# Where GpSimd issues the last weight casts, how the small vectors arrive, and three reorderings inside a tile

**Profiler page.** One profiled execution on the slowest core, in us unless ns is written; L12 is line 12 of the kernel. 1 busy time (PEld: TensorE's weight loads), 2 busy tenths in 40 slices (PEclk: granted clock), 3 DMA queues, 4 the chain that ended last, 5 costly groups with the idle time before them and its releaser, 6 DMA issues.

```text
span 2777.1 us, 41232 instructions; the slowest of 8 cores (2770.6 to 2777.1 us)
## 1 busy us (share of the span) xinstructions
PE 2523.8 (91%) x14675; PEld 1388.8 (50%) x14800; DVE 1275.2 (46%) x2196; ACT 1295.8 (47%) x2580; POOL 213.6 (8%) x252
## 2 busy tenths in 40 slices
PE   2888849699999999999999999999999999999997
PEld 1444424345545555555555555555554555555553
DVE  2566404244534544544445445354453454454443
ACT  3675433145445446435535534534544544543532
POOL 2331001001001000100100100100100100000010
PEclk9999969799999999999999999999999999999999
DMA  9999999974564564554555556456456447456343
GB/s 177 158 205 134 214 143 211 172 249 158 178 241 152 182 221 166 196 200 177 194 191 197 181 190 214 163 193 228 143 191 224 163 167 250 153 187 218 141 169 135
DMA packets 114707, 515.58 MB, mean 186 GB/s; under 512 B 9169, under 2 KB 48155, under 8 KB 66516
## 3 DMA queue, kind: packets, MB, share of 16 engines
q1 hardware_dynamic: 65998, 442.71, 46.3%
q0 software_dynamic: 48368, 69.97, 16.3%
q10 hardware_dynamic: 150, 0.26, 0.0%
HBM read 534.11 MB, written 55.61 MB: 212 GB/s over the span
## 4 chain that ended last, share of the span: by engine, by line
PE 75%; issue 9%; ACT 7%; DVE 3%; DMA 3%; another core or an unknown queue 2%; POOL 1%; SPq 0%; DVEq 0%; POOLq 0%; ACTq 0%
PE ps L365 37%; PE ps L390 15%; PE ps L407 15%; PE ps L429 2%; ACT rs L759 1%; DMA wsc<-w_in 1%; ACT xn L961 1%; DMA wsl<-wsc 1%; DVE ks L1268 1%; PE ps L655 1%; PE ps L654 1%; PE ps L555 1%; POOL wsc L1358 1%; DVE kt L1098 1%
## 5 line engine op out<-in xcount | busy, mean ns | idle before, releaser
L365 PE MATMUL ps<-Fm,wsl 128*128 128x384 bf16 (+1 forms) x5280 | 878.8, 328 | 31.7 <-DMA wsl<-wsc 30.1
L365 PEld LDWEIGHTS ps<-Fm,wsl 128*128 128x128 bf16 x5280 | 515.9, 98 | 390.4 <-issue 43.2
L390 PE MATMUL ps<-wsl,Fu 128*128 128x512 bf16 x2047 | 459.3, 379 | 3.7 <-issue 0.3
L365 PE MATMUL ps<-Fu,wsl 128*128 128x384 bf16 x2112 | 362.2, 331 | 0.0
L1039 ACT ACTIVATE a_e<-ps,colv 128x384 f32<-128x384 f32 x242 | 162.4, 671 | 368.4 <-PE ps L365 368.4
L390 PEld LDWEIGHTS ps<-wsl,Fu 128*128 128x128 bf16 x2112 | 205.7, 98 | 237.4 <-issue 0.5
L1319 DVE SCALAR_TENSOR_TENSOR a_e<-ps,colv,a_e 128x384 f32<-128x384 f32 x242 | 148.4, 613 | 310.6 <-ACT a_e L1039 310.1
L365 PEld LDWEIGHTS ps<-Fu,wsl 128*128 128x128 bf16 x2112 | 209.1, 99 | 145.6 <-issue 10.0
L407 PE MATMUL ps<-wsl,sg 128*128 128x512 bf16 x1034 | 228.7, 379 | 7.0 <-DMA wsl<-wsc 4.4
L970 ACT ACTIVATE sg<-ps 128x384 bf16<-128x384 f32 x176 | 85.3, 491 | 280.9 <-PE ps L365 280.7
L407 PEld LDWEIGHTS ps<-wsl,sg 128*128 128x128 bf16 x1056 | 103.1, 98 | 129.6 <-issue 9.5
(11 more groups left out here) (168 smaller groups left out, 2750.9 us busy)
## 6 DMA issues: line engine op xcount, KB each, us to landing
wsl<-wsc SPq DMA_DIRECT2D x374, 1024.0 KB, 5.9
wsl<-wsc SPq DMA_DIRECT2D x22, 768.0 KB, 6.2
y<-hb POOLq DMA_DIRECT2D x11, 1536.0 KB, 8.7
px<-xp SPq DMA_DIRECT2D x7, 2048.0 KB, 21.3
wsc<-w_in POOLq DMA_DIRECT2D x14, 1024.0 KB, 50.9
hb<-xf POOLq DMA_DIRECT2D x9, 1536.0 KB, 11.1
wsl<-wsc SPq DMA_DIRECT2D x22, 512.0 KB, 3.7
wsc<-w_up POOLq DMA_DIRECT2D x10, 1024.0 KB, 176.3
```

The costliest lines, as they stand in the source:

```text
L365: ins = pe.matmul(psb[u.b][:, 0:TT], wp[:, k, jc * 128:(jc + 1) * 128], src[:, k, 0:TT], start=(k == 0), stop=(k == 7))
L390: ins = pe.matmul(psb[u.b][:, 0:512], srcf[:, kc, b * 128:(b + 1) * 128], wp[:, kc, :], start=(kc == 0), stop=(kc == 7))
```

**Timings so far.**

- time, median of 3 runs: 2783.02 us (2776.54 to 3196.42)
- the profiled execution's time: 2778.63 us
- its span, slowest core: 2777.1 us
- PE busy: 2523.8 us (91%)
- ScalarE (ACT) busy: 1295.8 us (47%)
- VectorE (DVE) busy: 1275.2 us (46%)
- GpSimd (POOL) busy: 213.6 us (8%)
- chain that ended last: PE 75%, issue 9%, ACT 7%, DVE 3%, DMA 3%
- matmuls of the weight-stationary helper (line 365), of the row-stationary one (line 390), and of dn and wo (line 407), in that chain: 37%, 15%, 15% of the span

**Task.**

```python
u = rms_norm(h, norm_mix_g)
q, k, v, r, a_lr, c_in, g_gla, g_conf = split(u @ w_in)
log_a = log_sigmoid(a_lr @ w_alpha_up + b_alpha) / 16
o = gla_chunked(q * 128 ** -0.5, k, v, log_a)          # gated linear attention, 4 heads
br_gla = (rms_norm(o, gla_norm_g) * silu(r)) @ w_gla_o
c1, c2 = split(c_in)
c = layer_norm(causal_dwconv(c1 * sigmoid(c2), conf_dw_w, conf_dw_b), conf_ln_g, conf_ln_b)   # 31 taps
br_conf = silu(c) @ w_conf_o
h = h + (sigmoid(g_gla) * br_gla + sigmoid(g_conf) * br_conf) @ w_out
a, bv = split(rms_norm(h, norm_ffn_g) @ w_up)
a = causal_dwconv(a, ffn_dw_w, ffn_dw_b)               # 3 taps
h = h + (silu(a) * bv) @ w_down
return rms_norm(h, final_norm_g)
```

**Patch.** The float32 vectors come as one tensor `rows` of 64 rows that the host packs, loaded by one DMA of SyncE ahead of the rows of x, in place of a memset and 20 DMAs of ScalarE; the table `Tw` has its own semaphore. GpSimd issues one group of casts (a group is two pieces, at most) after its prefix, and the others between its operations of tile 0. ScalarE computes the first block's layer norm factor ahead of the attention's eight scalings, and the second's between the gates' evictions. TensorE does the scores behind the first of the three blocks of r, and the first matmuls of the decays before the last six matmuls of the first half of dn, not behind them.

```diff
-    cdw = dt("conf_dw_w", [CK, D], F32, "ExternalInput")
-    fdw = dt("ffn_dw_w", [3, DFF], F32, "ExternalInput")
+    rows_d = dt("rows", [NROW, D], F32, "ExternalInput")
...
-            def as_blocks(tag, g, gg, wp, srcf, nb):
+            def as_blocks(tag, g, gg, wp, srcf, nb, then=None):
                 for b in range(nb):
+                    if b == 1 and then is not None:
+                        then()
                     u = take(tag, g, gg, b)
...
                     for k0 in range(0, nk, 4):
+                        if ahead is not None and kbase + nk == nk_all and k0 == 4:
+                            ahead()
                         for b in range(nb):
...
-            def alpha_proj(g, TT):
+            def decay_in(g, TT):
                 u = take('alr', g)
...
                 ins.then_inc(filled[u.b], 1)
+
+            def decay_out(g, TT):
                 wait_drained('alr', g)
...
-            pe.wait_ge(cst_in, CST)
+            pe.wait_ge(cst_in, 16)
...
             def conv_weights():
+                pe.wait_ge(tw_in, 16)
...
-                for b in range(NB):
-                    gla_scores(b)
-                    kT_block(g, b)
-                r_proj(0)
+                def all_scores():
+                    for b in range(NB):
+                        gla_scores(b)
+                        kT_block(g, b)
+
+
+                r_proj(0, all_scores)
                 gla_out(0)
...
                 for gg in range(2):
-                    as_group(('dn', g, gg), gg, [('dn', gg, kp) for kp in range(3)], act_src, NB, [8, 8, 6])
-                    if gg == 0 and ti + 1 < NFULL:
-                        alpha_proj(g + 1, TT)
+                    decays = gg == 0 and ti + 1 < NFULL
+                    as_group(('dn', g, gg), gg, [('dn', gg, kp) for kp in range(3)], act_src, NB, [8, 8, 6],
+                             (lambda: decay_in(g + 1, TT)) if decays else None)
+                    if decays:
+                        decay_out(g + 1, TT)
...
-            act.wait_ge(rows_zero, 1)
-            for r_, nr, n_, src in vrows:
-                act.dma_start(out=vecs[r_:r_ + nr, 0, 0:n_], in_=src).then_inc(cst_in, 16)
-            act.dma_start(out=Tw[:, :], in_=tw_d[:, :]).then_inc(cst_in, 16)
             act.wait_ge(id_in, 16)
...
                     act.activation(out=g_r[:, :], in_=g_l[:, :], func=AF.Exp,
                                    scale=-0.5)._wait_ge(gln_done, ti + 1).then_inc(grstd_done, 1)
+
+                def gla_scale():
                     act.wait_ge(grstd_done, ti + 1)
...
+                r_evict(0, (0,))
                 for b in range(NB):
                     kT_evict(g, b)
-                r_evict(0)
+                r_evict(0, range(1, NB))
...
                 gla_rstd()
                 conv_norm(0)
-                gate_evict('gg', sg1, range(4, 8))
+                gla_scale()
+                gate_evict('gg', sg1, range(4, 6))
                 conv_norm(1)
+                gate_evict('gg', sg1, range(6, 8))
                 conv_norm(2)
...
-            for gi in range(3 + NPT + NPT // 2, ncast):
-                cast(gi)
+            late = 3 + NPT + NPT // 2
+            cast(late)
             pool.wait_ge(*prefix_over())
...
+                if ti == 0:
+                    cast(late + 1)
                 for m in range(8):
                     pool.tensor_tensor(Fm[1][:, m, 0:TT], mtmp[:, m % 2, 0:TT], sg1[:, m, 0:TT],
                                        ALU.add)._wait_ge(*empty('co', g, m)).then_inc(mg_done, 1)
+                if ti == 0:
+                    cast(late + 2)
                 pool.tensor_scalar(xn[:, 2, :], hb[g % 2][:, 2, :], st_r[:, 2:3], 0.0, ALU.mult, ALU.add)._wait_ge(
                     rstd_done, NPT + 1 + ti * 3 + (2 if ti + 1 < NFULL else 1)).then_inc(xn_done, 1)
+                if ti == 0:
+                    for gi in range(late + 3, ncast):
+                        cast(gi)
...
+            sp.dma_start(out=vecs[0:NROW, 0, :], in_=rows_d[:, :]).then_inc(cst_in, 16)
+            sp.dma_start(out=identf[:, :], in_=identf_d[:, :]).then_inc(id_in, 16)
             for b in range(PB):
                 r_ = (NPT - 1) * PT + b * 128
                 sp.dma_start(out=px[0][:, b, :], in_=xp[r_:r_ + 128, :]).then_inc(p0_in[b], 16)
-                if b == 0:
-                    sp.dma_start(out=identf[:, :], in_=identf_d[:, :]).then_inc(id_in, 16)
-            sp.dma_start(out=brow, in_=vin["conf_dw_b"][:, :]).then_inc(trow_in, 16)
+            sp.dma_start(out=Tw[:, :], in_=tw_d[:, :]).then_inc(tw_in, 16)
+            sp.dma_start(out=brow, in_=rows_d[R_CB:R_CB + 1, :]).then_inc(trow_in, 16)
```

More of the change, by code:

```diff
@@ L78, in build_program @@
     w_dn = dt("w_down", [DFF, D], F32, "ExternalInput")
[L79 to L83, removed]
-    cdw = dt("conf_dw_w", [CK, D], F32, "ExternalInput")
-    fdw = dt("ffn_dw_w", [3, DFF], F32, "ExternalInput")
+    final_g = dt("final_norm_g", [1, D], F32, "ExternalInput")
+    rows_d = dt("rows", [NROW, D], F32, "ExternalInput")
     tf_d = dt("conv_tf", [128, 2 * NR], F32, "ExternalInput")
@@ L234, in build_program @@
         fg_in = sem("fg_in")
-        rows_zero = sem("rows_zero")
+        tw_in = sem("tw_in")
         identb_done = sem("identb_done")
@@ L314, in build_program @@
         vecs = hb[1]
[L315 to L325, removed]
         def full(*name):
@@ L395, in tensor_program, with as_group @@
             halves = {'n': 0}
-            def as_group(tag, g, names, srcf, nb, nks):
+            def as_group(tag, g, names, srcf, nb, nks, ahead=None):
                 us = [take(*tag, b, hold=True) for b in range(nb)]
@@ L597, in tensor_program @@
                     p_state()
-                    alpha_proj(0, TT)
+                    decay_in(0, TT)
+                    decay_out(0, TT)
                     v_half(0, 0)
@@ L602, in tensor_program, with r_proj @@
                 ws_chunks('q', g, range(4), Fu, TT)
-                def r_proj(gg):
-                    as_blocks('r', g, gg, piece(('r', gg)), Fu, NB)
+                def r_proj(gg, then=None):
+                    as_blocks('r', g, gg, piece(('r', gg)), Fu, NB, then)
                 def c_proj(nm, gg):
@@ L925, in scalar_program, with r_evict @@
                     v_evict(0)
-                def r_evict(gg):
-                    for b in range(NB):
+                def r_evict(gg, bs=range(NB)):
+                    for b in bs:
                         u = U['r', g, gg, b]
@@ L1060, in vector_program @@
             n = {'rstd': 0}
-            dve.memset(vecs[0:NROW, 0, :], 0.0).then_inc(rows_zero, 1)
             dve.memset(pone[:, :], 1.0)
@@ L1450, in sync_program @@
             sp.dma_start(out=pwk[:, :, :], in_=wsc[1].rearrange("p (k j) -> p k j", k=8)).then_inc(pw_in, 16)
-            sp.dma_start(out=fgb[:, :], in_=vin["final_norm_g"].partition_broadcast(128)).then_inc(fg_in, 16)
+            sp.dma_start(out=fgb[:, :], in_=final_g.partition_broadcast(128)).then_inc(fg_in, 16)
             for i in range(2, NPT):
@@ L1529, in make_core_inputs @@
         "w_conf_o": sq("w_conf_o"), "w_out": sq("w_out"), "w_up": sq("w_up"), "w_down": sq("w_down"),
-        "conf_dw_w": sq("conf_dw_w"), "ffn_dw_w": sq("ffn_dw_w"),
         "identf": np.eye(128, dtype=np.float32),
@@ L1534, in make_core_inputs @@
     common.update(conv_tables())
-    for nm in ("norm_mix_g", "gla_norm_g", "conf_dw_b", "conf_ln_g", "conf_ln_b", "norm_ffn_g",
-               "b_alpha", "ffn_dw_b"):
-        common[nm] = sq(nm).reshape(1, -1)
+    rows = np.zeros((NROW, D), np.float32)
+    for r_, nm in ((R_G1, "norm_mix_g"), (R_GG, "gla_norm_g"), (R_CB, "conf_dw_b"), (R_LG, "conf_ln_g"),
+                   (R_LB, "conf_ln_b"), (R_G2, "norm_ffn_g")):
+        rows[r_] = sq(nm)
+    rows[R_CW:R_CW + CK] = sq("conf_dw_w")
+    rows[R_BA, 0:512] = sq("b_alpha")
+    taps = np.zeros((4, 3 * D), np.float32)
+    taps[0:3, 0:DFF] = sq("ffn_dw_w")
+    taps[3, 0:DFF] = sq("ffn_dw_b")
+    rows[R_FF:R_FF + 12] = taps.reshape(12, D)
+    common["rows"] = rows
     common["final_norm_g"] = np.asarray(inputs["final_norm_g"], dtype=np.float32).reshape(1, -1)
```

**Effect.** The kernel now needs 1.7% less time.

The changed kernel takes 2730.89 us in the median of four runs (2728.71 to 2735.21), the kernel before 2781.19 us in the median of its four (2776.54 to 3196.42). The ratio is 0.9828, with a 95% interval of 0.9815 to 0.9841: about 48 us less. Four of the six experiments ran on a second chip, on which the kernel before took 2787.38 us in the median; some executions there were disturbed, so these experiments are compared by their ratio to the kernel before, which leaves those out, and not by their medians. The other two (fewer casts, the decays put back) ran once each on one further chip, beside one run of the kernel before, 2783.78 us.

The account below looks back on a forecast made before the run. The prediction took the casts to bound the kernel up to the end of tile 0 and TensorE in the ten later tiles; 4 + 18 + 9 + 7 + 3 = 41 us off about 2779 gave 2738 us, range 2710 to 2762.

Parts of the forecast that it names:

- 37 us in ten later tiles: Tiles after tile 0: 37 us gained on convolution norms, scores, decays and the transposes' wait.
- GpSimd's wait of 47 us: TensorE's 47.3 us wait for GpSimd's scaling, before transposing attention output: removed, but expected back as waits for uncast weights.
- 4 us at the end of tile 0: Tile 0 should still end with the last cast: about 4 us gained, nothing counted for the packed rows.
- The convolution's norms first: conv_from's wait for the first block's normalisation, 21.1 us in 11, falls nearly whole: 18 us gained.
- 3 us at the transposes: Transposes' 19.5 us wait on later blocks mostly stays, VectorE's order unchanged and two more ScalarE table loads: 3 us gained.
- Scores behind a block of r: Scores' wait in the later tiles: 8.5 us and small gaps beside it go, 9 us gained.
- Decays a step sooner: Decays' wait in the later tiles: 7 us of 8.5 gained.

**Why the prediction was right, and where its terms were off.**

The forecast was a gain of 41 us, to 2738 us (2710 to 2762), from 4 us in tile 0 and 37 us in ten later tiles. Measured were 2730.89 us and a gain of about 48 us. The main cause of the gain is idle time and clock recovered in the later tiles: each went from 217.9 to 214.15 us, and the surplus of 1.4 to 3.3 us that three in nine of them had before is gone. More than half of it is one reordering on ScalarE, the first block's layer norm factor ahead of the attention's eight scalings, which alone gains 29 us. The largest wait that the change removed, 47 us of TensorE on GpSimd, brought nothing.

- **GpSimd's wait of 47 us would come back as waits for casts: right.** With only the casts interleaved, the kernel took 1.0000 times the time of before (0.9988 to 1.0012), with 72.9 us of waits for weights in place of 30.1; with only the casts put back into the changed kernel, a 56.2 us wait returned and the ratio was 0.9835 against 0.9828. The prediction named 30.1 us in five places, the last at 564.71 us; that last one belongs to dn's matmuls, which waited 4.4 us in two more places. By both together these waits grew from 34.5 to 78.5 us, 44.0 in place of the 47.3 removed. The DMA engines were at 1.02 to 1.07 of their time from 340 to 500 us in both orders. With six casts left out, tile 0 ended 50.6 us sooner, so it is their work that sets that end: in all eight kernels traced, tile 1 starts 17.3 to 18.6 us after the last cast has landed, in the mean of the cores. The Trainium skill (DMA: Bandwidth & Descriptors, in its table of what can be issued from where) has a cast during a DMA issued from GpSimd only, and all casts here are. By the trace, issuing them later did not make them end later: the last w_down cast was issued at 401.7 us in place of 383.8, and landed 156.5 us after that in place of 178.1, at 558.1 us in place of 561.9. The two kernels that differ from the one before in the casts' order alone and in the norms alone both have their last cast landed at 566.4 us in the mean of the cores, on one and the same chip.
- **4 us at the end of tile 0: the size was right (4.8), and it had no source.** The prediction gave none, and counted nothing for the packed rows. On the other chips the two variants without the packed rows start tile 1 at 585.0 us (only the casts interleaved) and 584.7 us (only the norms moved), with the last cast landed at 566.4 us; the three with the packed rows and all casts start it at 581.7 to 582.4, with the last cast at 563.7 to 564.0, whether the casts were interleaved or not. So 2 to 3 us go with the packed rows and the earlier start: the first matmul moved from 31.3 to 6.9 us, but the first transposes only from 36.3 to 30.2, since they wait for rows of x. No run had the packed rows alone, each of these figures is one execution, and where the other 2 us come from stays open; that the size was right is luck in part.
- **The convolution's norms first, 18 us, and 3 us at the transposes: right for the waits.** From the first half of c2 to the gc projections a tile without a fall of the clock takes 44.0 us in place of 46.2, 22 us in ten tiles where 21 were forecast. What was missing is the clock behind these waits. In the kernel before, TensorE's granted clock fell to about 0.5 behind the 1.9 us wait in a third of the tiles, and 16 matmuls took 4.16 us in place of 2.76. With this reordering alone no tile was longer and the kernel gained 29 us; with this reordering alone undone, the changed kernel had six or seven slow tiles in nine, a third of the falls behind the 1.72 us wait at the transposes, and kept only 9 us of its gain.
- **Scores behind a block of r, 9 us: undersized, about 13.** The prediction took the wait of 0.77 us and a little beside it. From the first k projection to the first half of c2 a tile takes 24.7 us in place of 26.1, 1.35 us less. Besides the wait itself a gap that stood under no releaser of note is gone, 0.3 to 0.4 us between the first scores and the transposes behind them; no run has this reordering alone.
- **Decays a step sooner, 7 us: wrong, about 2.** The prediction asked what the wait of 0.77 us was for, and not what it hid. From the gc projections to the second half of dn a tile takes 131.2 us in place of 131.4; with the decays alone put back, tiles take 214.3 to 214.5 us in place of 214.15. The new wait of 0.67 us is for VectorE's additions, which must free the banks that the second half of dn takes.

The sum came out near because the errors in the two small steps cancel, which is luck: 16 us predicted for scores and decays, and 16 measured, 1.6 us per tile, both by these stretches and by the tiles' lengths once the norms are first. Without the clock the ten tiles gave 37.5 us where 37 were forecast; the clock, 7 us on the slowest core over the nine tile distances, was left out. The effects do not add: the norms alone gain 29 us, everything but the norms 9 us, all together 48 us. Most of the 10 us between are clock that only the norms' reordering keeps: in the nine tile distances, in the mean of the cores, the three gains are 24.9, 7.7 and 39.1 us, so 6.5 us of it stand there, and the rest is within the intervals of the ratios.

The two table loads more per tile on ScalarE, 1.28 us each by the trace and 28 us in all, cost nothing that shows: TensorE's wait at those transposes fell a little. The Trainium skill (ScalarE: Activation LUTs, section What ACT_TABLE_LOAD costs) gives 1.28 us for the load, as here, and about as much again for a drain; the trace does not show that drain, the next activation starts within 0.02 us of the load's end (a load at 1279.29 us for 1.28 us, the next eviction at 1280.58 us).

**What to carry to other kernels.**

A long wait in front of a resource that is already full is not a gain to be had: look at what is busy during the wait (here DMA at 1.03 of its time) and at the next wait for the same resource, and price the removal by when the resource is done. Before an operation is moved out of a gap, write down what the gap hides, above all the release of buffers that the next step takes. A wait of 2 us on TensorE can cost more than itself (here 1.91 us cost up to 1.7 more), and what it costs shows in its clock and in how unequal the tiles are; compare tile lengths on all cores before adding up single gains.

**What the runs showed of the hardware.**

- The granted clock fell to 0.50 to 0.53 for about 3 us behind a wait of 1.91 us, or of 1.72 us, with TensorE busy before and otherwise busy after it. How often it did depended on the rest of the tile: three of nine tiles at a length of 217.9 us, six or seven of nine at 216.3 us, none where conv_from's wait was 0.3 us or less and the transposes' 1.29 us. The falls are regular: on seven of the eight cores of the kernel before they came in every third of these nine tiles, 655 us apart. The waits of 1.29 us that the changed kernel keeps were not followed by it in tiles 1 to 9, as all these are equal. The Trainium skill (TensorE: Matmul & The Clock Gate, section A second HAM failure mode: psum-queue depth-cycling) describes a kernel that cycles through the PSUM banks and whose short idles between groups of matmuls make the clock alternate between its two levels; the trace agrees in that short idles bring the lower level (0.50 to 0.53 granted), and differs in that a single wait of 1.91 or 1.72 us was enough. Why some of these waits are followed by the fall and others are not stays open.
- With six of the eighteen casts of w_up and w_down left out, the DMA share in tile 0 was still 1.01 to 1.05 from 340 to 500 us: a share near 1 told that the engines were the limit, and not how much work stood behind it.
